# Token halves of 256 and 288 columns, and the byte at which their tiles begin

### What is the reference?

```python
def swiglu(h, w_up, w_down):
    a, b = jnp.split(h @ w_up, 2, axis=-1)
    return (jax.nn.silu(a) * b) @ w_down
...
    h = rmsnorm(x, norm_g[0]) * (1 + mod[:, 1]) + mod[:, 0]
    x = x + 0.5 * mod[:, 2] * swiglu(h, w_up1, w_down1)
    h = rmsnorm(x, norm_g[1]) * (1 + mod[:, 4]) + mod[:, 3]
    z = h @ w_in
...
    merged = gates[:, :, 0] * (pool_y @ w_pool_out) + gates[:, :, 1] * (ret_y @ w_ret_out)
    x = x + mod[:, 5] * (merged @ w_o)
    h = rmsnorm(x, norm_g[2]) * (1 + mod[:, 7]) + mod[:, 6]
    x = x + 0.5 * mod[:, 8] * swiglu(h, w_up2, w_down2)
```

### What was edited?

The halves become 256 tokens and 288 (224 prompt and 32 sample) in all products of h, u, m, y and r. `tmp`, `acted` and `prod` get room for 288 columns in each part; `warm` grows from 64 to 80 floats, and unused tiles of 32 floats stand before the low parts, so that the high and low parts of h, u, m, y and r begin at bytes 32 and 160 of 256. The second halves now begin 1024 bytes after the first. The group sums of the retention branch and the pool maps keep 272 columns.

```diff
+WIDE = (TP // 2, T - TP // 2)
+HALF = (0, TP // 2, T)
...
-        tmp = sb("tmp", [2, T])
+        tmp = sb("tmp", [4, WIDE[1]])
         rstd = sb("rstd", [T])
-        acted = sb("acted", [2, 2, HT])
-        prod = sb("prod", [2, 2, HT])
-        warm = sb("warm", [64])
+        acted = sb("acted", [2, 2, WIDE[1]])
+        prod = sb("prod", [2, 2, WIDE[1]])
+        warm = sb("warm", [80])
...
-                yp_hi, yp_lo = sb("yp_hi", [GROUPS, T], F32R, st2), sb("yp_lo", [GROUPS, T], F32R, st2)
+                yp_hi = sb("yp_hi", [GROUPS, T], F32R, st2)
+                sb("before_yp_lo", [32], stack=st2)
+                yp_lo = sb("yp_lo", [GROUPS, T], F32R, st2)
...
-                m_hi, m_lo = sb("m_hi", [KD // 2, T], F32R, st2), sb("m_lo", [KD // 2, T], F32R, st2)
-            ry_hi, ry_lo = sb("ry_hi", [HEADS, T], F32R, st), sb("ry_lo", [HEADS, T], F32R, st)
+                m_hi = sb("m_hi", [KD // 2, T], F32R, st2)
+                sb("before_m_lo", [32], stack=st2)
+                m_lo = sb("m_lo", [KD // 2, T], F32R, st2)
+            ry_hi = sb("ry_hi", [HEADS, T], F32R, st)
+            sb("before_ry_lo", [32], stack=st)
+            ry_lo = sb("ry_lo", [HEADS, T], F32R, st)
...
             def cols(hf):
-                return slice(hf * HT, (hf + 1) * HT)
+                return slice(HALF[hf], HALF[hf + 1])
...
-                        last = form(acc[:, 2 * bank + b, 0:HT], lambda a, kk: w[a][:, b, kk, :],
+                        last = form(acc[:, 2 * bank + b, 0:WIDE[hf]], lambda a, kk: w[a][:, b, kk, :],
                                     parts(h_hi, h_lo, hf), KD)
...
-                            last = product(acc[:, 2 * (n % 2) + hf, 0:HT], lambda a, kk: w[a][:, kk, :],
+                            last = product(acc[:, 2 * (n % 2) + hf, 0:WIDE[hf]], lambda a, kk: w[a][:, kk, :],
                                            parts(u_hi, u_lo, hf), HK,
...
-                    act.activation(acted[:, p, 0, :], acc[:, 2 * p, 0:HT], ACT.Silu).then_inc(acted_ok, 1)
+                    act.activation(acted[:, p, 0, 0:WIDE[hf]], acc[:, 2 * p, 0:WIDE[hf]], ACT.Silu).then_inc(acted_ok, 1)
...
-                    dve.tensor_tensor(prod[:, p, 0, :], acted[:, p, 0, :], acc[:, 2 * p + 1, 0:HT],
+                    dve.tensor_tensor(prod[:, p, 0, 0:WIDE[hf]], acted[:, p, 0, 0:WIDE[hf]], acc[:, 2 * p + 1, 0:WIDE[hf]],
                                       ALU.mult).then_inc(acc_free[p], 1)
```

More of the change, by code:

```diff
@@ L255, in scaled_x @@
         def scaled_x(q):
-            return tmp[:, q % 4 // 2, q % 2 * HT:(q % 2 + 1) * HT]
+            return tmp[:, q % 4, 0:WIDE[q // KD]]
         def own_spans(half):
-            return ((0, HT, 0),) if half == 0 else ((HT, TP, 0), (TP, T, 1))
+            return ((0, HALF[1], 0),) if half == 0 else ((HALF[1], TP, 0), (TP, T, 1))
         def square_of(n):
-            return prod[:, n % 2, :, :].rearrange("p a t -> p (a t)")
-        sq_sum = tmp[:, 1, :]
+            return prod[:, n % 2, :, :].rearrange("p a t -> p (a t)")[:, 0:T]
+        sq_sum = tmp[:, 2:4, :].rearrange("p a t -> p (a t)")[:, 0:T]
         def late_square(c, hf):
-            return acted[:, c, hf, :]
-        late_sum = prod[:, 0, 1, :]
+            return acted[:, c, hf, 0:WIDE[hf]]
+        late_sum = prod[:, 0, 1, 0:WIDE[1]]
         def map_tile(g):
-            return prod[:, g % 2, :, :].rearrange("p a t -> p (a t)")
+            return prod[:, g % 2, :, :].rearrange("p a t -> p (a t)")[:, 0:T]
         def mod_cols(s, j=0, n=24):
@@ L423, in odd_h @@
                 kk, half = q % KD, q // KD
-                own = slice(half * HT, (half + 1) * HT)
+                own = slice(HALF[half], HALF[half + 1])
                 rounded.step(2)
@@ L452, in add_outs_squares @@
                 for hf in range(2):
-                    own = slice(hf * HT, (hf + 1) * HT)
+                    own = slice(HALF[hf], HALF[hf + 1])
                     total = late_sum if hf else sq_sum[:, own]
@@ L456, in add_outs_squares @@
                     pool.wait_ge(sq_added, added.at())
-                    pool.tensor_tensor(total, sq_sum[:, own], prod[:, 0, hf, :], ALU.add).then_inc(sq_added, 1)
+                    pool.tensor_tensor(total, sq_sum[:, own], prod[:, 0, hf, 0:WIDE[hf]], ALU.add).then_inc(sq_added, 1)
                     added.step()
                     pool.wait_ge(sq_added, added.at())
-                    pool.tensor_tensor(total, total, prod[:, 1, hf, :], ALU.add).then_inc(sq_added, 1)
+                    pool.tensor_tensor(total, total, prod[:, 1, hf, 0:WIDE[hf]], ALU.add).then_inc(sq_added, 1)
                     added.step()
@@ L815, in group_sum @@
                 for hf in range(2):
-                    last = pe.matmul(ps_sum[:, hf, 0:HT], const[:, K_ONE:K_ONE + P], src[:, cols(hf)],
+                    last = pe.matmul(ps_sum[:, hf, 0:HT], const[:, K_ONE:K_ONE + P], src[:, hf * HT:(hf + 1) * HT],
                                      start=True, stop=True)
@@ L882, in gate_out @@
                                 take(hf)
-                                product(acc[:, 2 * hf, 0:HT], lambda a, kk: w[a][:, 0, kk, :], parts(yp_hi, yp_lo, hf), 4)
+                                product(acc[:, 2 * hf, 0:WIDE[hf]], lambda a, kk: w[a][:, 0, kk, :], parts(yp_hi, yp_lo, hf), 4)
                             for hf in range(2):
@@ L895, in gate_out @@
                             take(hf)
-                            product(acc[:, 2 * hf, 0:HT], lambda a, kk: w[a][:, 0, kk, :], parts(yp_hi, yp_lo, hf), 4)
-                            done(hf, product(acc[:, 2 * hf + 1, 0:HT], lambda a, kk: w[a][:, 1, kk, :],
+                            product(acc[:, 2 * hf, 0:WIDE[hf]], lambda a, kk: w[a][:, 0, kk, :], parts(yp_hi, yp_lo, hf), 4)
+                            done(hf, product(acc[:, 2 * hf + 1, 0:WIDE[hf]], lambda a, kk: w[a][:, 1, kk, :],
                                              parts(ry_hi, ry_lo, hf), 4))
@@ L908, in last_outs @@
                                 for b in (2 * p, 2 * p + 1):
-                                    last = product(acc[:, b, 0:HT], lambda a, kk: w[a][:, kk, b * P:(b + 1) * P],
+                                    last = product(acc[:, b, 0:WIDE[hf]], lambda a, kk: w[a][:, kk, b * P:(b + 1) * P],
                                                    parts(m_hi, m_lo, hf), 4)
@@ L1029, in round_h @@
                 for a, b, g in own_spans(half):
-                    last = act.activation(h_hi[:, kk, a:b], to[:, a - half * HT:b - half * HT], ACT.Identity,
+                    last = act.activation(h_hi[:, kk, a:b], to[:, a - HALF[half]:b - HALF[half]], ACT.Identity,
                                           bias=coef[:, s, 0, kk, g:g + 1], scale=1.0)
@@ L1034, in round_h @@
                     for a, b, g in own_spans(half):
-                        part = to[:, a - half * HT:b - half * HT]
+                        part = to[:, a - HALF[half]:b - HALF[half]]
                         last = act.activation(part, part, ACT.Identity, bias=coef[:, s, 0, kk, g:g + 1], scale=1.0)
@@ L1047, in square_pair @@
                 act.wait_ge(acc_free[p], pairs[p].at(1))
-                to = acted[:, :, hf, :] if c else prod[:, :, hf, :]
-                act.activation(to, x[:, 4 + 2 * c:6 + 2 * c, hf * HT:(hf + 1) * HT], ACT.Square).then_inc(x_squared, 1)
+                to = (acted if c else prod)[:, :, hf, 0:WIDE[hf]]
+                act.activation(to, x[:, 4 + 2 * c:6 + 2 * c, HALF[hf]:HALF[hf + 1]], ACT.Square).then_inc(x_squared, 1)
             def turn_outs(s):
@@ L1122, in ffn @@
                                 if q == KD + 2:
-                                    swish(0)
-                            swish(1)
-                            swish(0)
+                                    swish(0, 0)
+                            swish(1, 0)
+                            swish(0, 1)
                             split(0)
-                            swish(1)
+                            swish(1, 1)
                             continue
@@ L1133, in ffn @@
                         for hf in range(2):
-                            swish(hf)
+                            swish(hf, hf)
                     split(half, W_DOWN)
@@ L1479, in scale @@
                     for a, b, g in own_spans(half):
-                        last = dve.scalar_tensor_tensor(scaled_x(q)[:, a - half * HT:b - half * HT], x[:, q % KD, a:b],
+                        last = dve.scalar_tensor_tensor(scaled_x(q)[:, a - HALF[half]:b - HALF[half]], x[:, q % KD, a:b],
                                                         coef[:, s, 1, q % KD, g:g + 1], rstd[:, a:b],
@@ L1501, in make_h @@
                     for a, b, g in own_spans(half):
-                        last = dve.scalar_tensor_tensor(h_lo[:, kk, a:b], scaled_x(q)[:, a - half * HT:b - half * HT],
+                        last = dve.scalar_tensor_tensor(h_lo[:, kk, a:b], scaled_x(q)[:, a - HALF[half]:b - HALF[half]],
```

56 lines of the change are left out of this document (29 added, 27 removed).

### What did one profiled run look like?

One profiled execution on the slowest core, in us unless ns is written; L12 is line 12 of the kernel. 1 busy time (PEld: TensorE's weight loads), 2 busy tenths in 40 slices (PEclk: granted clock), 3 DMA queues, 4 the chain that ended last, 5 costly groups with the idle time before them and its releaser, 6 DMA issues.

```text
span 2432.7 us, 41647 instructions
## 1 busy us (share of the span) xinstructions
PE 2383.7 (98%) x18501; PEld 2314.4 (95%) x18501; DVE 1422.6 (58%) x2322; ACT 661.0 (27%) x912; POOL 223.9 (9%) x244
## 2 busy tenths in 40 slices
PE   7999999999999999999999999999999999999998
PEld 2999999999999999999999999998989998999997
DVE  3786885643753678673368778837454446333333
ACT  3321222423322422122242112124332124212222
POOL 1110110200100211000011101011010011000001
PEclk9999999999999999999999999999999999999999
DMA  8455563321232355542245556432123232223321
GB/s 266 144 165 160 169 174 110 86 72 43 83 94 82 95 166 158 162 142 82 72 130 169 154 163 176 138 106 80 44 67 96 79 112 71 82 79 110 87 69 65
DMA packets 396801, 279.95 MB, mean 115 GB/s; under 512 B 9834, under 2 KB 370770, under 8 KB 396494
## 3 DMA queue, kind: packets, MB, share of 16 engines
q1 hardware_dynamic: 374675, 204.73, 29.5%
q0 software_dynamic: 18432, 67.12, 9.1%
q10 hardware_dynamic: 3515, 5.45, 0.6%
HBM read 273.86 MB, written 3.40 MB: 114 GB/s over the span
## 4 chain that ended last, share of the span: by engine, by line
PE 91%; DVE 6%; ACT 1%; DMA 1%; SPq 0%; issue 0%; POOL 0%; DVEq 0%; ACTq 0%
PE acc L541 82%; PE acc L929 3%; DVE tmp L1480 2%; PE acc L566 1%; DVE rstd L1451 1%; PE ps_sum L790 1%; DVE w_lo L1369 1%; DVE h_lo L1502 1%; PE ps_sum L816 1%; DMA ada_raw<-in_w_ada 0%; PE acc L594 0%; PE ps_mod L635 0%; PE ps_mod L797 0%; PE ps_misc L759 0%; PE ps_misc L652 0%; ACT w_hi L1001 0%
## 5 line engine op out<-in xcount | busy, mean ns | idle before, releaser
L541 PE MATMUL acc<-h_hi,w_hi 128*128 128x272 f32 x3584 | 1034.3, 289 | 4.1 <-DVE k L1703 3.8
L541 PE MATMUL acc<-h_lo,w_hi 128*128 128x272 f32 x3584 | 1030.3, 287 | 0.0
L541 PE MATMUL acc<-h_hi,w_lo 128*128 128x272 f32 x3584 | 1029.5, 287 | 0.0
L541 PEld LDWEIGHTS acc<-h_hi,w_hi 128*128 128x128 f32 x3584 | 675.8, 189 | 5.8 <-DVE k L1703 4.2
L541 PEld LDWEIGHTS acc<-h_lo,w_hi 128*128 128x128 f32 x3584 | 675.7, 189 | 0.4
L541 PEld LDWEIGHTS acc<-h_hi,w_lo 128*128 128x128 f32 x3584 | 675.7, 189 | 0.0
L1369 DVE TENSOR_TENSOR w_lo<-raw,w_hi 128x2048 fp32r<-128x2048 f32 (+3 forms) x210 | 412.7, 1965 | 257.4 <-ACT w_hi L1001 257.1
L1001 ACT ACTIVATE w_hi<-raw 128x2048 fp32r<-128x2048 f32 (+1 forms) x216 | 359.0, 1663 | 334.1 <-PE acc L541 231.4
L541 PE MATMUL acc<-u_hi,w_hi 128*128 128x272 f32 x1408 | 406.8, 289 | 0.0
L541 PE MATMUL acc<-u_hi,w_lo 128*128 128x272 f32 x1408 | 405.2, 288 | 0.0
L541 PE MATMUL acc<-u_lo,w_hi 128*128 128x272 f32 x1408 | 403.8, 287 | 0.0
(11 more groups left out here) (219 smaller groups left out, 2386.7 us busy)
## 6 DMA issues: line engine op xcount, KB each, us to landing
raw<-in_w_up SPq DMA_DIRECT2D x176, 512.0 KB, 5.2
ada_raw<-in_w_ada POOLq DMA_DIRECT2D x128, 512.0 KB, 4.1
raw<-in_w_in SPq DMA_DIRECT2D x72, 512.0 KB, 4.5
raw<-in_w_down SPq DMA_DIRECT2D x64, 384.0 KB, 4.2
raw<-in_w_down SPq DMA_DIRECT2D x64, 320.0 KB, 3.4
raw<-in_w_o SPq DMA_DIRECT2D x16, 512.0 KB, 4.3
ada_raw<-in_w_ada SPq DMA_DIRECT2D x10, 512.0 KB, 5.3
raw<-in_w_pool_out SPq DMA_DIRECT2D x16, 256.0 KB, 2.8
```

What stands on the lines that cost most here:

```text
L541: last = mm(out, ws(a, kk), xs(b, kk), start=(kk == 0 and n == 0), stop=(kk == nk - 1 and n == 2))
```

### What were the times without the change?

| | before |
|---|---|
| device time, median of 3 | 2435.39 us |
| profiled execution, its own time | 2434.7 us |
| span of the profile | 2432.7 us |
| TensorE matmul busy | 2383.7 us (98%), 18501 instructions |
| TensorE weight load busy | 2314.4 us (95%), 18501 instructions |
| VectorE busy | 1422.6 us (58%) |
| ScalarE busy | 661.0 us (27%) |
| GpSimd busy | 223.9 us (9%) |
| granted TensorE clock, mean | 0.995 |
| chain that ended last | PE 91%, DVE 6%, ACT 1%, DMA 1% |
| of it, matmuls of line 541 | 82% |

### Did it help?

Slower: a run takes 0.76% more time than it did.

The kernel after takes 2454.2 us (median of 4 runs, 2450.67 to 2455.61) against 2434.62 us for the kernel before on the same chip (2433.13 to 2437.7): a ratio of 1.0076, with a 95% interval of 1.0064 to 1.0088. It is 19.6 us slower, where 15 us less were forecast.

The account below looks back on a forecast made before the run. TensorE was taken to bound the kernel through the distance between matmul starts. Gains of 14.2 us (h, u) and about 2 us (y, m, r), less about 1 us, were written as 2435.4 - 15.4, about 2420 us, range 2412 to 2436 us.

Parts of the forecast that it names:

- What bounds the kernel, and where to look: Whole kernel: TensorE bounds it, busy 98% of the span, 91% of the chain; what counts is the distance between matmul starts.
- the price of a column: Long matmuls: 0.43 ns a column, linear in length, giving 116.4 ns for 256 columns and 130.2 ns for 288.
- the 14 us of gain: Products of h and u: 246.6 ns a pair against 248.5 before, over 7488 pairs, 14.2 us if u has h's rates.
- its terms, 14.2 + 2 - 1: Whole kernel: 14.2 us gained in h and u, about 2 in y, m and r, about 1 lost to evictions and waits.
- The second wrong term: Down product (u): assumed to have the same two rates as h, 116.4 ns for 256 columns and 130.2 for 288.
- the place is a fixed extra of 1.9 ns: Up product halves of 272 columns: bytes 224 and 96 cost about 1.9 ns a matmul more than bytes 160 and 32.
- The slower way that the forecast named: Long pairs: 118.3 ns floor for 256 columns, 288 keeping its extra 1.9 ns; 250.4 ns a pair, about 2450 us; slower 0.10.
- no other engine would matter: Rest of the kernel: apart from TensorE's matmuls, longer evictions and stage-opening waits, nothing else on the path moves.
- The waits where stages open: Stage openings: the larger half lengthens these waits and evictions by some tenths of a microsecond each, about 1 us in all.

### Why was the prediction wrong?

The main cause: a 288-column matmul from bytes 32 and 160 (its start address modulo 256) takes 133.3 ns from start to start, where a straight line through the measured lengths gave 130.2 ns. With TensorE alone, no other engine at work and no PSUM reads, the same matmul takes 133.2 to 133.3 ns, so the cost is its own.

- What bounds the kernel, and where to look, was right: TensorE's distance of starts. Before and after, TensorE holds 91% of the chain that ended last, and 17 of the 19.6 us are found in the distances of h and u (9 us in 5376 pairs of halves of h, 8 us in 2112 pairs of u).
- The step that failed is the price of a column: the forecast took 0.43 ns a column from a 256-column and a 272-column stream, held it to be the same at every length, and used it both downwards and upwards. Upwards it failed: 16 more columns cost 10.0 ns in place of 6.9. On 7488 pairs the missing 3.1 ns are 23 us, more than the 14 us of gain that the forecast counted (its terms, 14.2 + 2 - 1, give 15.2 us in all; it wrote 15.4). Downwards it came near in the products of h (116.4 ns forecast for 256 columns, 116.9 ns in one timeline, 117.2 ns over the whole trace, 4 us in all), and that is luck: the two streams differed in more than length. The 256 columns were those of the v product, weights that stream from byte 128 (the forecast said byte 0) past h as the stationary operand, and that product takes 113.6 in place of 118.1 ns where h begins at bytes 64 and 192.
- The second wrong term is the down product. Its 256 columns take 119.4 ns on average where 116.4 were forecast, 3.0 ns x 2112 = 6 us. A run of its sequence with TensorE alone gives 119.9 ns, so it is neither the evictions nor SBUF traffic. Streams of 256 columns from the same bytes in another sequence take 116.7 ns, and in the kernel after the first block of each of the eight down products, which follows an up product, takes 117.1 ns, while 54 of the 64 blocks take 119.8 ns, in either of the two PSUM banks that they use in turn. The rate depends on what ran before, and why is not settled.
- The reading "the place is a fixed extra of 1.9 ns" was right only for 272 columns at those two bytes. Moving the tiles alone, with halves of 272, left the time as it was (2434.8 against 2434.2 us), since each u half took over the other's rate, as a fixed extra would have it. But place and length cannot be added: with TensorE alone, 264 columns take 116.7 ns from byte 64 and 123.3 ns from byte 32, while 288 columns vary by 1.1 ns between those bytes.
- The slower way that the forecast named, a floor of 118.3 ns for 256 columns and an extra on 288, ended at 2450 us, near the 2454.2 us measured, but partly by luck. Half of it is near what happened: the 288 columns took 133.3 ns (132.1 in that case). The floor does not exist: 256 columns of h ran at 116.9 ns in the kernel and at 116.7 ns with TensorE alone.
- That no other engine would matter was right: VectorE and ScalarE were as busy as before (1423.1 and 661.2 us), and the rates of 40 combinations of length and byte with both at work in SBUF were those of the quiet chip but for one. The waits where stages open, put at 1 us, come out near that: TensorE's waits grew by 4 us, but 3.2 us of this are waits for DMAs (`more_raw`, `ada_raw`) before the first product of h.

The same cost then gave a faster kernel: halves of 264 and 280 columns with the parts beginning at bytes 64 and 192 take 116.7 + 127.8 ns with TensorE alone, and the complete kernel takes 2409.5 us, 1.1% less than the kernel before (95% interval of the ratio 0.9874 to 0.9907). The same split 32 bytes lower takes 2455.8 us, and the change's own 256 and 288 columns moved to bytes 64 and 192 take 2434.5 us, as before. So neither a length nor a place is good or bad by itself, as six complete kernels show together (the kernel before took 2434.2 to 2436.1 us beside them):

| halves | parts at bytes 32 and 160 | parts at bytes 64 and 192 |
|---|---|---|
| 256 and 288 | 2454.2 us | 2434.5 us |
| 264 and 280 | 2455.8 us | 2409.5 us |
| 272 and 272 | 2434.8 us | 2450.1 us |

What the steps are made of stays open. Weight loads of 32 columns in place of 128 take at most 3.4 ns off a matmul and leave 7 to 13 ns over the columns' own time at 2.4 GHz (288 columns from byte 32: 133.3 ns with either), so the length of the load is at most a part of it. Shifting the weights by 64 bytes shifts which start is cheap for 272 columns (from byte 64, 127.1 ns become 123.3 ns), so the place of the weights has a share in it too.

### What carries over to other kernels?

Where matmuls follow each other without a gap, the time of one is its distance to the next start, and it is not a smooth function of the column count: measure each length at each start byte before a split is chosen, in a small kernel with TensorE alone, in the sequence in which the kernel issues them (the pairs measured so had the right sign for each complete kernel that came out faster or slower clear of the noise, though not the right size: 264 and 280 columns from bytes 64 and 192 were expected at 2400 us and took 2409.5 us). Two lengths and two bytes are not enough to extrapolate from, least of all to a length longer than those measured. A tile moved by 32 bytes can be worth more than a change of the tiling: 46 us of 2450 here, with the same instructions.

### What did the runs show of the hardware?

- The distances go in steps. Five lengths at four bytes, measured with TensorE alone, hold twelve values, 116.7 ns four times and 123.3 and 133.3 ns three times each, with 264 columns from byte 64 as fast as 256 from byte 32. All lie 6.7 to 13.4 ns over the columns' own time at 2.4 GHz, the level of the clock that was granted (264 columns: 110.0 ns; 272: 113.3; 288: 120.0). The Trainium skill's "TensorE: Matmul & The Clock Gate", in "Wait — 56ns, not 53.3ns?", gives the columns' time plus about 2.5 ns for matmuls without a gap, 115.8 ns for 272 columns as an estimate from it; the traces of these float32r products with a new weight load each do not agree, with 123.3 to 126.7 ns, and the measurement decides.
- The byte of the weights counts together with the byte of the moving operand. In the v product the moving weights and their 256 columns never moved, but its stationary operand h did: from bytes 32 and 160 a matmul takes 118.1 ns, from bytes 64 and 192 113.6 ns, over the whole trace of each kernel. The timeline of the v product in the kernel with 264 and 280 columns from bytes 64 and 192, where the kernel before took 118.3 ns a matmul:

```profile
504.82 0.28 PE L549 MATMUL acc<-w_hi,h_hi 128*128 128x256 f32 x1
...
510.60 0.28 PE L549 MATMUL acc<-w_hi,h_hi 128*128 128x256 f32 x1
```

  51 matmuls in 5.78 us are 113.3 ns each. The same page of the Trainium skill says, in "Step-by-step: what each phase is for", that TensorE reads weights and moving operand through two independent ports, so that a load takes no read bandwidth from the running matmul. Here the place of the operand that is loaded alone changes the distance by 4.5 ns a matmul, so for these float32r operands the two reads are not without effect on each other; whether that happens at the ports is not shown.
- One length at one place can run at two rates: with TensorE alone, 256 columns from bytes 32 and 160 took 116.7 ns in a stream of 48, 116.9 ns in a sequence of 33 behind 288 columns from byte 0, and 119.9 ns in the same sequence behind 288 columns from byte 32. A block kept its rate to its end: in the kernel after, 10 of the 64 blocks of u ran at 117.1 ns and 54 at 119.8 ns.
